# 64 bytes in front of the shared SBUF space of a hybrid attention block on eight cores

**Trace summary.** One profiled execution on the slowest core, in us unless ns is written; L12 is line 12 of the kernel. 1 busy time (PEld: TensorE's weight loads), 2 busy tenths in 40 slices (PEclk: granted clock), 3 DMA queues, 4 the chain that ended last, 5 costly groups with the idle time before them and its releaser, 6 DMA issues.

```text
span 345.9 us, 4440 instructions; the slowest of 8 cores (344.9 to 345.9 us)
## 1 busy us (share of the span) xinstructions
PE 339.4 (98%) x1624; PEld 271.5 (78%) x1624; DVE 279.2 (81%) x337; ACT 247.4 (72%) x335; POOL 1.0 (0%) x7
## 2 busy tenths in 40 slices
PE   8799999999999999999999999999999999999996
PEld 6477788888888888888887578687788788888886
DVE  3689699868986575557589975989999989998894
ACT  4886779757974464533959688877889888788870
POOL 0000000000000000000000000000000000000000
PEclk9999999999999999999999999999999999999999
DMA  7999344350898866669729999999999999999701
GB/s 184 297 296 259 127 121 125 121 163 13 265 315 270 242 192 143 206 191 288 209 72 297 312 335 333 339 323 331 316 343 300 338 334 331 321 322 324 260 2 61
DMA packets 23781, 83.21 MB, mean 241 GB/s; under 512 B 2768, under 2 KB 3152, under 8 KB 23760
## 3 DMA queue, kind: packets, MB, share of 16 engines
q1 hardware_dynamic: 22896, 81.47, 75.4%
q10 hardware_dynamic: 864, 1.46, 1.3%
HBM read 82.40 MB, written 0.52 MB: 240 GB/s over the span
## 4 chain that ended last, share of the span: by engine, by line
PE 89%; DMA 5%; DVE 4%; SPq 1%; ACT 1%; issue 0%
PE ps L1033 27%; PE ps L1035 26%; PE ps L1034 26%; DMA w_raw<-wt 3%; DMA w_raw<-xt 3%; DVE w_lo L748 2%; PE ps L1312 1%; PE ps L1302 1%; PE ps L1335 1%; PE ps L1179 1%; PE ps L1283 1%; PE ps L1280 1%; PE ps L1136 1%; PE ps L1271 1%; PE ps L1072 0%; DVE merged L986 0%
## 5 line engine op out<-in xcount | busy, mean ns | idle before, releaser
L748 DVE TENSOR_TENSOR w_lo<-w_raw,w_hi 128x1024 fp32r<-128x1024 f32 (+1 forms) x63 | 73.7, 1207 | 7.0 <-ACT w_hi L510 7.0
L510 ACT ACTIVATE w_hi<-w_raw 128x1024 fp32r<-128x1024 f32 (+1 forms) x63 | 64.7, 1044 | 17.0 <-PE ps L1035 16.8
L510 ACT ACTIVATE w_hi<-w_more 128x1024 fp32r<-128x1024 f32 x41 | 43.1, 1060 | 8.0 <-PE ps L1035 7.8
L748 DVE TENSOR_TENSOR w_lo<-w_more,w_hi 128x1024 fp32r<-128x1024 f32 x41 | 48.4, 1218 | 0.1
L748 DVE TENSOR_TENSOR w_lo<-w_gt,w_hi 128x1024 fp32r<-128x1024 f32 x32 | 37.9, 1218 | 2.5 <-ACT w_hi L510 2.5
L1033 PE MATMUL ps<-w_hi,xo_hi 128*128 128x512 f32 x96 | 38.8, 404 | 0.0
L510 ACT ACTIVATE w_hi<-w_gt 128x1024 fp32r<-128x1024 f32 x32 | 33.4, 1059 | 6.1 <-PE ps L1035 6.0
L1034 PE MATMUL ps<-w_lo,xo_hi 128*128 128x512 f32 x96 | 37.6, 392 | 0.0
L1035 PE MATMUL ps<-w_hi,xo_lo 128*128 128x512 f32 x96 | 37.6, 392 | 0.0
L1033 PE MATMUL ps<-w_hi,act_u_hi 128*128 128x512 f32 (+1 forms) x68 | 26.1, 383 | 0.0
L1033 PE MATMUL ps<-w_hi,act_h_hi 128*128 128x512 f32 x64 | 26.0, 406 | 0.0
(11 more groups left out here) (225 smaller groups left out, 691.2 us busy)
## 6 DMA issues: line engine op xcount, KB each, us to landing
w_raw<-wt SPq DMA_DIRECT2D x57, 512.0 KB, 6.8
w_more<-wt SPq DMA_DIRECT2D x41, 512.0 KB, 17.9
w_gt<-wt SPq DMA_DIRECT2D x32, 512.0 KB, 15.9
w_gates<-wt SPq DMA_DIRECT2D x9, 512.0 KB, 4.7
w_raw<-xt SPq DMA_DIRECT2D x8, 512.0 KB, 8.9
w_raw<-xh SPq DMA_DIRECT2D x6, 448.0 KB, 6.6
w_gates<-xh SPq DMA_DIRECT2D x2, 448.0 KB, 8.3
w_raw<-wt SPq DMA_DIRECT2D x2, 256.0 KB, 7.3
```

Of the source, the lines that this page charges most:

```text
L510: a.activation(w_hi[:, m % SLOTS, 0:size], raw_piece(n, size), ACT.Copy).then_inc(hi_done, 1)
L748: v.tensor_tensor(w_lo[:, s, 0:size], raw_piece(w_at(m), size), w_hi[:, s, 0:size].bitcast(F32), ALU.subtract).then_inc(lo_done, 1)
```

**Old kernel.**

| stage | moving | stationary |
|---|---|---|
| low rank (L1063) | `xg` | `wa_both` |
| K and KA, all heads | `xg` | `w_hi`, `w_lo` |
| SKV, SQ, GQ, GB, V, GG, GA | `w_hi`, `w_lo` | `xo_hi`, `xo_lo` (SKV also `xg`, V also `gt`, 256 columns) |
| Z (L1136) | `a_low` | `w_a2` |
| G 0 to 7 | `kend` | `w_hi`, `w_lo` (pieces of x here) |
| BS, BG, O, U, D | `w_hi`, `w_lo` | `act_s`, `act_o`, `act_m`, `act_h`, `act_u` |

**Reference program.**

```python
hn = rmsnorm(h, norm_mix)
proj = hn @ w_in                     # gla q|k|v|g|low rank, swa q|k|v, gate_a, gate_b
y_gla = gla_branch(...) @ w_branch_gla   # gated linear attention, chunks of 64, 4 heads
y_swa = swa_branch(...) @ w_branch_swa   # window attention, 16 heads, 4 key heads
merged = sigmoid(gate_a) * y_gla + sigmoid(gate_b) * y_swa
h = h + merged @ w_out
u = square(relu(rmsnorm(h, norm_mlp) @ w_up))
h = h + u @ w_down
```

**Change tried.** One tile of 16 floats per partition, 64 bytes, is allocated behind `h_rs` and in front of the shared space. Nothing reads or writes it. The shared space then starts at 107136 = 837 x 128, and all its tiles move up by 64 bytes; its highest end moves from 227904 to 227968. The instructions and their order stay as they are.

```diff
@@ -253,6 +253,7 @@
         h_rs = sb("h_rs", [P, 1])
 
 
+        sb("to_128", [P, 16])
         a_floats, c_floats = 2 * KB * SEQ, 3 * GLA_HEADS * P
 
         with ExitStack() as region:
```

**Effect.** The kernel now needs 0.74% less time.

The changed kernel takes 346.01 us (median of 6 runs, 345.49 to 346.49) against 348.68 (6 runs, 347.68 to 349.23) for the kernel before, run beside it: ratio 0.9926, interval 0.9906 to 0.9946. The forecast was 344.9 us, 0.991 of the 348.01 it started from, with a range from 343.6 to 347.1. In some executions the cores of a die run at a lower granted clock; ratios and intervals here compare only those without it, while the medians are of all executions, so a ratio can differ a little from the quotient of two medians.

What follows compares the result with a forecast made beforehand. TensorE's matmul stream, busy 98% of the span, was taken as the bound. Gains 2.2 + 1.3 + 0.2 + 0.25 less 0.5, 0.1 and 0.2 made 3.15 us, hence 344.9 us from a median of 348.01; range 343.6 to 347.1.

Steps and rivals of the forecast that it cites:

- full effect: Main case: all large matmul operands aligned, settled pitch 226.7 ns; 344.9 us, from 343.6 to 345.7, chance 0.68.
- The bound: Whole kernel: TensorE's matmul stream sets the end; other engines change by 0, or ScalarE gives 0.4 us as other bound.
- The same place within 128 bytes: Large matmuls: pitch is 226.7 ns when moving and stationary operands lie at the same place modulo 128 bytes.
- (a): K blocks and G: 330 matmuls, moving tile 64 past a multiple of 128, stationary on one, 233.5 to 226.7 ns: 2.2 us.
- (b): 540 matmuls with act_* or SKV's xg stationary 64 past a multiple of 128, moving on one: 2.4 ns each, 1.3 us.
- (d): Given back at some 24 restarts after true breaks that change pairing, 19 to 26 ns each: 0.5 us.
- (e): Gains off the path: 0.1 us beside VectorE's chain from gate_a to act_m_lo, 0.2 us at the last t_e transposes.
- (c): 256-column matmuls, 96 in V and 24 at the end: 0.2 us gained; 0.25 us more from steps after pairing switches.
- switches: Steps after each switch between pairings: the settling cost there disappears when nothing switches, 0.25 us (bounds 0 and 0.5).
- Half of it: Rival: only one pairing gains, moving-off falling just to 229.1 ns or only stationary-off gaining; 346.6 to 347.0 us, chance 0.13.
- No effect: Rival: low against high addresses of the two tiles set the pitch, so 64 bytes change nothing; 348.0 us, chance 0.13.
- The clock: Rival: a denser stream of columns lowers the granted clock; with 2% lost the time is 351 us, chance 0.06.

Runs made afterwards that it cites:

- e1: Shared space put 128 bytes further up instead of the change's 64, against the kernel before: ratio 1.0011, 348.8 us.
- e2: Shared space put 192 bytes up, its tiles on multiples of 256, against the kernel before: ratio 1.0077, 350.89 us.
- e6: Shared space put 320 bytes up, 256 more than in the changed kernel, against the kernel before: ratio 0.992, 346.41 us.
- e5: Changed kernel plus a second unused 64-byte tile ahead of w_raw, all tiles 64 past a multiple of 128; against the kernel before: ratio 0.9959, 346.52 us.
- e8: As the changed kernel, but gt_hi and gt_lo left at their old addresses, against the kernel before: ratio 0.9929, 345.97 us.
- e3: Shared space put 32 bytes up, half of the change, against the kernel before: ratio 1.0043, 349.48 us.

**Why the prediction was right, and where its sum was off.**

The sign, the mechanism and the size class came as forecast: faster by 0.7%, from pitches of TensorE alone. But the sum of 3.15 us was too large: the medians of the spans fell by 2.12, those of the runs by 2.6 or so (0.74% of 348.68). That gain lies in the 2.3 to 4.4 us which the forecast gave the full effect; the time itself, 346.01, lies above the full effect's 345.7, because the kernel before took 0.67 us more beside it than the 348.01 that the forecast started from. By its steps:

- **The bound.** Right. Only the pitch changed, and the span followed it. DMA, ScalarE and VectorE cost nothing more or less, as taken (0 us, not the 0.4 of the other bound).
- **What decides the pitch.** "The same place within 128 bytes" was too wide a reading of two distances of 64. It is the signed distance on a period of 256 bytes (e1, e2, e6), and no address of its own (e5). For this change both readings give distance 0, so the error cost nothing here, which is luck: the change did not put the width of the reading to the test. Applied to e2 it would have forecast the changed kernel's time for one that is slower than before.
- **(a) off/on, 2.2 us.** Right. All K blocks together, -0.91, and G, -1.16, make -2.07 us, which leaves some 0.1 for the restarts in them.
- **(b) on/off, 1.3 us, with (d), 0.5 us given back, and (e), 0.1 us off the path.** The pitch was right, 226.7. The gain was not: from BS to the last matmul the table has -0.46 us. (b) without the 24 matmuls of SKV is 516 x 2.4 = 1.24; less two thirds of (d), 0.35, and (e)'s 0.1 that is 0.8. Cut at two starts that VectorE sets, the same 516 matmuls show where it went (us, medians of eight cores; the three differences make -0.50):

| stretch, by the times of the kernel before | matmuls of (b) | full gain | before | after less before |
|---|---|---|---|---|
| first `act_s` matmul to `gate_a` of 232.32 | 73 | 0.18 | 19.77 | -0.12 |
| to the `act_u` matmul of 271.94 | 156 | 0.37 | 39.61 | -0.04 |
| to the last matmul | 287 | 0.69 | 71.10 | -0.34 |

One step that failed is in (e). It ends the stretch in which VectorE sets the time with act_m_lo of 242.47 and says that VectorE keeps up later, from a round at 292 us; but the earlier trace rows already have VectorE busy for 20.00 of the 20 us from 250 to 270. From `gate_a` of 232.32 to 280.1 us it has some 0.3 us of idle time, at 248.51, and none in the 31.6 us behind that, on any core. TensorE's next matmul that reads a new `w_lo` starts 0.39 and 0.40 us behind the end of that conversion (timelines of VectorE and TensorE; the first conversions of the two rows end at 258.15 and 271.54):

```profile
256.93 2.35 DVE L748 TENSOR_TENSOR w_lo<-w_more,w_hi 128x1024 fp32r<-128x1024 f32 x2
...
258.54 0.39 PE L1034 MATMUL ps<-w_lo,act_h_hi 128*128 128x512 f32 x1
...
270.32 4.62 DVE L748 TENSOR_TENSOR w_lo<-w_raw,w_hi 128x1024 fp32r<-128x1024 f32 x4
...
271.94 0.40 PE L1034 MATMUL ps<-w_lo,act_u_hi 128*128 128x512 f32 x1
```

The same two starts in the changed kernel:

```profile
256.37 0.39 PE L1035 MATMUL ps<-w_lo,act_h_hi 128*128 128x512 f32 x1
...
269.76 0.40 PE L1035 MATMUL ps<-w_lo,act_u_hi 128*128 128x512 f32 x1
```

The 0.39 to 0.40 us hold on all eight cores before and after, and between the two starts lie 13.39 us (median) in both kernels. So VectorE sets the time for most of 40 us and not for the 10 of (e), and what TensorE gains there, or loses at restarts, is waited away. e1 says the same from the other side: there each of the 156 matmuls costs 4.3 ns more, 0.67 us, and the stretch grew by 0.20. The chain of the page doesn't show it, as it runs through the matmuls there; no run made VectorE faster in this stretch.

The other step that failed is (d): it took 26 ns for a restart, from a run of `xo` that had settled after few steps. In the last stretch TensorE sets the time; of the 0.69 us it got 0.34, or 0.38 without the 256-column matmuls at its end, and 0.31 over its seven restarts, that of 271.94 included, are 44 ns each, where (d) had 19 to 26. In a U or D round twelve products with `act_h` follow the break, then 24 with `act_u` and twelve with `act_h` without one. The twelve behind the break took 11 x 230.9 ns after the change against 11 x 229.1 before: 20 ns more, where the full pitch gain would be 11 x 2.4 = 26 ns less. A restart at distance 0 costs 11 x (230.9 - 226.7) = 46 ns there, and the pairing of before paid nothing measurable over its settled pitch. In every second round the break ends otherwise, distance 0 settles sooner, and the blocks of before and after are equal to 0.01 us. What a round gains comes from its unbroken part: some 0.05 us in the 24 steps with `act_u` and 0.03 in the twelve with `act_h` behind them. The cost of restarts is read from starts; no run took a break away.
- **(c) 256-column matmuls, 0.2 us, and switches, 0.25 us.** The first half had the wrong sign. Half of the best 512-column pitch is 113.3, but at distance 0 a 256-column matmul takes 120.0, more than at any other distance tried. V became 0.30 us longer where 0.16 less was expected, and e8 shows that this hangs on `gt`'s address. The step that failed is the choice of "half of the way down" between two bounds of which none reached below zero: the earlier trace rows showed one price of one distance, nothing showed that distance 0 is the cheapest for every width, and the bound of 0 excluded a loss without a reason. The 24 at the end lost 0.04 us too (2.71 to 2.75 us over 23 steps). Of the switches something came in G (-1.16 where 168 x 6.8 ns are 1.14, though three of its steps begin with a restart) and nothing in V.
- **(e) 0.2 us off the path at the last `t_e`.** Right. The gap before the last transposes of `t_e` grew from 0.36 to 0.50 us, and the stage by 0.15. The chain of the changed kernel shows VectorE there (start us, us, what):

```profile
75.71 0.47 PE ps L1137 x2
...
84.48 1.08 DVE kend L904
85.56 1.01 DVE t_e L843
86.61 0.98 PE ps L1180 x7
```

At `gate_a`, and again from the U rounds behind 280 us on, VectorE waits for TensorE as before, a little less (timeline of VectorE in the changed kernel, in answer to the earlier trace rows, where it was 1.03 and 0.67 us):

```profile
230.17 0.69 DVE L984 SCALAR_TENSOR_TENSOR gate_a<-gate_a,ps 128x512 f32<-128x512 f32 x1 [0.94 <-PE ps L1036]
...
289.90 0.75 DVE L1013 TENSOR_SCALAR u_tok<-ps,h_rs 128x512 f32<-128x512 f32 x1 [0.60 <-PE ps L1036]
```

- **The rivals.** "Half of it" falls with the pitches: `kend` and `act_u` are both at 227. "No effect", by low and high addresses, falls with e1. With it falls what was drawn from the Trainium skill, "SBUF — State Buffer", section "Who interferes with whom": two independent read ports would leave the pitch of the moving operand alone, but here the moving ring stayed where it was, the stationary `act_u` was shifted by 64 bytes, and its runs went from 229.1 to 227.0 ns, and by 64 bytes more to 233.0. Nor do the lines of 16 bytes (same page, "Specifications (TRN2)"), as the prediction read them, agree with e3: 32 bytes are whole lines too, and took the runs of `act_u` from 229.1 to 233.5 ns. The clock stayed at 1.00.

In short, (a) and the `t_e` part of (e) were paid out at their price; of the 1.0 us by which the sum was too large, 0.46 were lost at `gt` (0.16 expected, -0.30 had) and 0.34 from BS on (0.80 expected, 0.46 had), to a stretch behind VectorE four times as long as (e) had and to restarts that cost twice what (d) had; the two overlap in that stretch, so the 0.34 can't be split between them. The rest, 0.2, is spread over K, the switches and the start, which was 0.13 us longer.

**What to carry to other kernels.**

Where TensorE is the bound, read the pitch of unbroken runs for each pair of moving and stationary tile: two prices for one shape may mean that addresses count, and here a tile of 64 bytes was worth 0.7%. What to set is the distance between the two operands on a period of 256 bytes, for each pair and width by itself, not an alignment of all tiles. And a better settled pitch is worth nothing in a run that breaks before it has settled, nor in a stretch where TensorE waits for another engine, even if the profile shows it busy. So count the steps between breaks, and look for engines without idle time, before multiplying.

**What the runs showed of the hardware that was not expected.**

Pitch of settled fp32r matmuls against the start of the moving operand less that of the stationary one, modulo 256 bytes (means or medians of all steps on eight cores that lie at least eight behind a break; for 256 columns, the steps with `gt` in V; at +64 first the kernel before, then e8):

| moving less stationary | 512 columns | 256 columns |
|---|---|---|
| 0 | 226.7 ns | 119.7 ns |
| +64 | 229.0 ns | 115.6 and 117.3 ns (runs of 113.4 or of 117.8) |
| -64 | 233.3 ns | 117.2 ns |
| +32 | 233.3 ns | 117.2 ns |
| -32 | 233.3 ns | not tried |
| 128 | 232 to 233 ns, uneven | 119.2 ns |

Distance 0 is the best for 512 columns and the dearest for 256; 128 is bad for both. The 256-column figures are not fixed by the distance alone: the last 24 matmuls, with `act_u`, have 117.2 ns at +64, 113.3 at -64 and 120.0 at 0. What in the chip makes it so, and whether other types have it, stays open: the runs show the dependence, not its cause. At distance 0 a run needs about eight steps of 224 to 236 ns behind a break before it is at 226.7 (means by step over eight cores), and the pairing at +64 gets to its own 229.0 with hardly any loss.
